# First FFN's second product in groups of 8, 8 and 6 contraction tiles, with packed last units and one more tile by token halves

**Profiler page.** How to read it: one execution, slowest core, us unless ns; L and a number is a source line. 1 busy time by engine, 2 the same in 40 slices (tenths; PEclk the granted TensorE clock), 3 DMA queues, 4 the chain that set the end, 5 groups by cost and what they waited for, 6 DMA issues and landing times.

```text
span 555.5 us, 8688 instructions; the slowest of 8 cores (552.8 to 555.5 us)
## 1 busy us (share of the span) xinstructions
PE 539.2 (97%) x3374; PEld 432.3 (78%) x3374; DVE 347.5 (63%) x505; ACT 250.0 (45%) x467; POOL 100.3 (18%) x69
## 2 busy tenths in 40 slices
PE   9999999999999999999999999999999999999974
PEld 8878889999999999888888889879585766633421
DVE  3859999999999998873773233875671355200001
ACT  5744555666666665851222245554732355110010
POOL 0011454242333331000000000075431200000000
PEclk9999999999999999999999999999999999999999
DMA  8962045242424313527096252499896999999993
GB/s 216 274 225 77 17 136 152 77 153 77 148 81 126 104 44 110 148 96 222 31 338 207 90 197 75 149 278 327 250 281 196 320 335 335 337 313 287 335 335 126
DMA packets 23224, 105.90 MB, mean 191 GB/s; under 512 B 2704, under 2 KB 3088, under 8 KB 17296
## 3 DMA queue, kind: packets, MB, share of 16 engines
q1 hardware_dynamic: 23184, 105.35, 59.9%
HBM read 105.08 MB, written 0.26 MB: 190 GB/s over the span
## 4 chain that ended last, share of the span: by engine, by line
PE 77%; DVE 12%; DMA 6%; issue 3%; ACT 1%; DVEq 0%; POOL 0%; ACTq 0%; POOLq 0%
PE psum L313 20%; PE psum L315 20%; PE psum L314 20%; DMA wring<-w_own 6%; PE psum L1163 5%; PE psum L895 3%; PE psum L1090 2%; PE psum L792 2%; DVE hres L1528 1%; DVE swlo L435 1%; DVE hres L1641 1%; DVE wlo L507 1%; DVE fo L1633 1%; PE psum L593 1%; DVE xl L634 1%
## 5 line engine op out<-in xcount | busy, mean ns | idle before, releaser
L497 ACT ACTIVATE whi<-raw 128x1024 fp32r<-128x1024 f32 x43 | 45.1, 1056 | 71.5 <-PE psum L315 69.9
L313 PE MATMUL psum<-ah,whi 128*128 128x512 f32 (+1 forms) x197 | 72.4, 368 | 0.0
L314 PE MATMUL psum<-al,whi 128*128 128x512 f32 (+1 forms) x197 | 72.2, 366 | 0.0
L315 PE MATMUL psum<-ah,wlo 128*128 128x512 f32 (+1 forms) x197 | 72.2, 366 | 0.0
L313 PE MATMUL psum<-xch_t,swhi 128*128 128x256 f32 x256 | 71.0, 277 | 1.0 <-ACT psum L1235 1.0
L314 PE MATMUL psum<-xcl_t,swhi 128*128 128x256 f32 x256 | 70.8, 277 | 0.0
L315 PE MATMUL psum<-xch_t,swlo 128*128 128x256 f32 x256 | 70.8, 277 | 0.0
L507 DVE TENSOR_TENSOR wlo<-raw,whi 128x1024 fp32r<-128x1024 f32 x36 | 44.0, 1229 | 40.2 <-ACT whi L497 39.8
L313 PE MATMUL psum<-xh,whi 128*128 128x512 f32 (+1 forms) x160 | 58.7, 367 | 1.2 <-DVE xl L634 1.2
L315 PE MATMUL psum<-xh,wlo 128*128 128x512 f32 (+1 forms) x160 | 57.2, 358 | 0.0
L314 PE MATMUL psum<-xl,whi 128*128 128x512 f32 (+1 forms) x160 | 57.2, 357 | 0.0
(11 more groups left out here) (250 smaller groups left out, 1048.2 us busy)
## 6 DMA issues: line engine op xcount, KB each, us to landing
wring<-w_own SPq DMA_DIRECT2D x45, 1024.0 KB, 14.5
raw<-w_ffn SPq DMA_DIRECT2D x32, 512.0 KB, 5.1
stage<-w_pairs SPq DMA_DIRECT2D x32, 512.0 KB, 4.7
wring<-w_own SPq DMA_DIRECT2D x8, 768.0 KB, 17.1
raw<-w_kv SPq DMA_DIRECT2D x11, 512.0 KB, 5.7
wring<-w_own SPq DMA_DIRECT2D x4, 640.0 KB, 10.1
raw<-w_ffn SPq DMA_DIRECT2D x8, 256.0 KB, 6.7
hres<-x_t SPq DMA_DIRECT2D x8, 256.0 KB, 8.3
```

The lines of the kernel that those rows point to most:

```text
L313: e.matmul(dst, lhs_hi, rhs_hi, start=start, stop=False, skip_group_check=True)
L314: e.matmul(dst, lhs_hi, rhs_lo, start=False, stop=False, skip_group_check=True)
L315: return e.matmul(dst, lhs_lo, rhs_hi, start=False, stop=stop, skip_group_check=True)
L497: e.activation(whi[n0 % RING][:], raw[n0 % RING][:], ACT.Copy).then_inc(S["hi_ready"], 1)
```

**Starting point.**

| | before |
|---|---|
| median of 3 runs | 555.16 us (554.8 to 555.53) |
| the profiled execution's own time | 557.24 us |
| its span, slowest core | 555.5 us (all cores 552.8 to 555.5) |
| TensorE busy | 539.2 us, 97% |
| VectorE, ScalarE, GpSimd busy | 63%, 45%, 18% |
| granted TensorE clock | 1.000 on the slowest core |
| HBM read | 105.08 MB, 190 GB/s over the span |
| chain that ended last | PE 77%, DVE 12%, DMA 6%, issue 3% |
| last wait of the chain for own weights | from 511.77 us, 35.10 us long |
| VectorE's `hres` add (L1641) in that chain | 0.33 to 0.43 us near 351 us, 0.87 us at 370.42 us, where GpSimd works |

**Computes.**

```python
def _swiglu(x, w1, w2):
    gate, up = jnp.split(x @ w1, 2, axis=-1)
    return (jax.nn.silu(gate) * up) @ w2
...
        f = _swiglu(_rmsnorm(h, ffn1_pre_w[l]), ffn1_w1[l], ffn1_w2[l])
        h = h + 0.5 * _rmsnorm(f, ffn1_post_w[l])
        m = _token_mixer(_rmsnorm(h, mix_pre_w[l]), ...)
        h = h + _rmsnorm(m, mix_post_w[l])
        f = _swiglu(_rmsnorm(h, ffn2_pre_w[l]), ffn2_w1[l], ffn2_w2[l])
        h = h + 0.5 * _rmsnorm(f, ffn2_post_w[l])
```

**Modification.** The second product's 22 contraction tiles are grouped 8, 8, 6 instead of 8, 7, 7. The last group's eight output tiles, six contraction tiles each, are packed one behind another into six full units, so that two output tiles can begin or end within a unit, and `out_made` counts the ones that end within one. Output tiles 4 to 7 instead of 5 to 7 are computed by token halves. Two banks change places. The first contraction step of output tiles 0 and 1 is put ahead of the last fast product of the first FFN. The sum and the broadcast of the first half's norm are placed earlier within tile 4's second half. VectorE's sums of squares of the second half go to GpSimd, and the last square of each half goes into the column sums as it is. The mixer's third, second and first units lag by 3, 1 and 0 steps instead of 2, 0 and 0. A nineteenth slot takes one own unit; eight own units instead of six are issued before the mixer's units, and nine instead of eight before its fifth. `postm_row` is loaded before the mixer's units.

```diff
-PART = [8, 7, 7]
-PART0 = [0, 8, 15]
+PART = [8, 8, 6]
+PART0 = [0, 8, 16]
...
-W1_UNITS, W2_UNITS = 2 * PLAIN, len(PART) * KD
+W1_UNITS, W2_UNITS = 2 * PLAIN, NJ
...
+LAST = UM - PART[2]
+
+
+def w2_tile(part, m, k):
+    if part < 2:
+        return W1_UNITS + KD * part + m, k
+    i = PART[2] * m + k
+    return LAST + i // KD, i % KD
...
+SHORT_SLOT = SLOTS
...
-SLOT_ORDER = [0, 1, 16, 2, 3, 4, 5, 12, 15, 9, 11, 6, 7, 17, 8, 10, 13, 14]
-SLOT_OF = [n % EARLY_SLOTS if n < EARLY_UNITS else SLOT_ORDER[(n - EARLY_UNITS) % SLOTS] for n in range(len(OWN_UNITS))]
+FIRST_OWN = [0, SHORT_SLOT, 1, 2, 3, 4, 5, 6, 7, 0, 1, 2, 3, 4, 5, 6]
+SLOT_ORDER = [7, 0, 16, 1, 2, 3, 4, 12, 15, 9, 11, 5, 6, 17, 8, 10, 13, 14]
+SLOT_OF = [FIRST_OWN[n] if n < EARLY_UNITS else SLOT_ORDER[(n - EARLY_UNITS) % SLOTS] for n in range(len(OWN_UNITS))]
...
-WHOLE = KD - 3
+WHOLE = KD // 2
...
-AS_IT_IS = (CKV,)
+AS_IT_IS = (POST1, POST1 + 1, CKV)
...
-    F_BANK = [4, 5, 6, 0, 7, 1, 2, 3]
+    F_BANK = [4, 5, 6, 7, 0, 1, 2, 3]
+    BY_UNIT_END = {WHOLE - 1: LAST + 3, KD - 1: UM}
+    BY_OUTPUT = [m for m in range(KD) if m not in BY_UNIT_END]
+
+    def output_done(e, m):
+        if m in BY_UNIT_END:
+            e.wait_ge(S["unit_used"], BY_UNIT_END[m])
+        else:
+            e.wait_ge(S["out_made"], BY_OUTPUT.index(m) + 1)
...
-    LAG = 2
+    LAGS = (0, 1, 3)
...
-                    sp.wait_ge(S["unit_used"], W1_UNITS + KD * (1 + (slot >= 4) + (slot >= 6)))
+                elif slot < EARLY_SLOTS or slot == SHORT_SLOT:
+
+
+                    sp.wait_ge(S["unit_used"], W1_UNITS + KD if slot < 4 else UM if slot == EARLY_SLOTS - 1 else LAST)
...
-            early = iter(range(GATES))
-            part1, part2 = W1_UNITS + KD, W1_UNITS + 2 * KD
+            early = iter([0, 2, 3, 4, 5, 6, 7, 1, *range(8, GATES)])
+            part1 = W1_UNITS + KD
             for n in range(W1_UNITS, UM):
-                if n - RING - 1 in (part1, part1 + 1, part1 + 2, part1 + 3, part2, part2 + 1):
+                if n - RING - 1 in range(part1, part1 + 4) or n == UM - 1:
                     own(next(early))
...
+            for _ in range(3):
+                own(next(early))
+            sp.wait_ge(S["lo_ready"], W1_UNITS + 3 * RING + 2)
+            sp.dma_start(postm_row[:], rows[:, 0, :]).then_inc(S["postm_landed"], 16)
             for n in range(UM, UM + RING):
                 load(sp, wkv[n - UM], n)
 
             for n in range(UM + RING, U_END):
-                for _ in range({UM + RING: 2, UM + RING + 4: GATES - 8}.get(n, 0)):
+                for _ in range({UM + RING: 1, UM + RING + 4: GATES - 9}.get(n, 0)):
                     own(next(early))
                 load(sp, wkv[n - UM], n)
...
-            sp.dma_start(postm_row[:], rows[:, 0, :]).then_inc(S["postm_landed"], 16)
...
-            def second(part, ms, t=slice(0, T), end=True, between=None):
-
-                for k in range(PART[part]):
+            def second(part, ms, t=slice(0, T), end=True, between=None, ks=None):
+
+                for k in ks or range(PART[part]):
                     j = PART0[part] + k
                     pe.wait_ge(S["al_ready"], j + 1)
                     for m in ms:
-                        n0 = W1_UNITS + KD * part + m
-                        if k == 0:
+                        n0, i = w2_tile(part, m, k)
+                        if k == 0 or i == 0:
                             pe.wait_ge(S["lo_ready"], n0 + 1)
-                        hi, lo = tile(n0, k)
+                        hi, lo = tile(n0, i)
                         mm = s3(pe, hi, lo, ah[:, j, t], al[:, j, t], psum[:, F_BANK[m], t], j == 0, j == NJ - 1)
-                        if end and k == PART[part] - 1:
+                        if end and i == KD - 1:
                             mm.then_inc(S["unit_used"], 1)
+                        elif end and j == NJ - 1:
+                            mm.then_inc(S["out_made"], 1)
...
-            second(0, (0, 1))
+            for p, j in STEPS[:-1]:
+                product(p, j)
+            second(0, (0, 1), ks=range(1))
+            product(*STEPS[-1])
+            second(0, (0, 1), ks=range(1, PART[0]))
...
             def first_norm(k):
-                if k == 3:
+                if k == 1:
                     sum_columns(pe, POST1)
-                if k == 6:
+                if k == 5:
                     broadcast(pe, POST1)
...
             for k in range(KD):
-                if k in (0, 2, 4):
-                    m = WHOLE + k // 2
-                    act.wait_ge(S["unit_used"], part2 + m + 1)
+                if k in (0, 1, 3, 5):
+                    m = WHOLE + (k + 1) // 2
+                    output_done(act, m)
                     half_out(act, m, 1)
...
-                    if half == 0 and k in (2, 3):
-                        split_lo(dve, UM + k - 1)
-                    if half == 0 and k in (0, 3, 6):
-                        accumulate(dve, POST1 + 1, k // 3)
+                    if half == 0 and k in (2, 4):
+                        split_lo(dve, UM + k // 2)
...
+            for m in range(WHOLE, KD):
+                accumulate(pool, POST1 + 1, m - WHOLE)
             pool.wait_ge(S["h_ready"], KD)
             pool.wait_ge(S["unit_used"], UM)
```

More of the change, by code:

```diff
@@ L239, in build @@
                + [u + 86016] + [xh_at + 8192 * i for i in range(len(KEY_SLOTS))]
-               + [raw_at + 8192 * i for i in range(len(RAW_SLOTS))] + [xh_at + 24576])
+               + [raw_at + 8192 * i for i in range(len(RAW_SLOTS))] + [xh_at + 24576] + [u + 69632])
     wring = [at(f"wring{i}", [P, OWN_SIZE], F32, a) for i, a in enumerate(slot_at)]
@@ L267, in build @@
     dec = at("dec", [P, RH, TB, OWN], F32, u + 106496)
-    postm_row = at("postm_row", [P, HALF], F32, u + 110592)
+    postm_row = at("postm_row", [P, HALF], F32, u + 110720)
     post2_row = at("post2_row", [P, HALF], F32, dg_at)
@@ L305, in build @@
             "xch_ready xcl_ready pool_sum dve_sum combo_hi combo_lo combo_used seed_p6 seed_p3 seed_p4 gate1_ready "
-            "gate2_ready p5_kept sum_ready low_ready high_ready x_again").split()
+            "gate2_ready p5_kept sum_ready low_ready high_ready x_again out_made").split()
     sems += [f"stage{i}{h}_landed" for i in range(STAGES) for h in range(2)]
-    sems += [f"bank{b}_read" for b in range(8)] + [f"own{i}" for i in range(SLOTS)]
+    sems += [f"bank{b}_read" for b in range(8)] + [f"own{i}" for i in range(SLOTS + 1)]
     S = {n: nc.alloc_semaphore(n) for n in sems}
@@ L685, in own @@
                     sp.wait_ge(S[done], value)
-                elif slot < EARLY_SLOTS:
-                    sp.wait_ge(S["unit_used"], W1_UNITS + KD * (1 + (slot >= 4) + (slot >= 6)))
+                elif slot < EARLY_SLOTS or slot == SHORT_SLOT:
+                    sp.wait_ge(S["unit_used"], W1_UNITS + KD if slot < 4 else UM if slot == EARLY_SLOTS - 1 else LAST)
                 elif slot == VALUE_SLOT:
@@ L758, in mixer_half @@
                 t = HALVES[half]
-                lags = [LAG if half == 0 and c == 2 else 0 for c in range(len(banks))]
+                lags = [LAGS[c] if half == 0 else 0 for c in range(len(banks))]
                 for step in range(KD + max(lags)):
@@ L826, in product @@
                 mm.then_inc(S["combo_used"], 1)
-            for p, j in STEPS:
-                product(p, j)
-            def second(part, ms, t=slice(0, T), end=True, between=None):
-                for k in range(PART[part]):
+            def second(part, ms, t=slice(0, T), end=True, between=None, ks=None):
+                for k in ks or range(PART[part]):
                     j = PART0[part] + k
@@ L846, in second @@
                 return mm
-            second(0, (0, 1))
+            for p, j in STEPS[:-1]:
[3 more added lines that the diff above has]
+            second(0, (0, 1), ks=range(1, PART[0]))
             pe.wait_ge(S["gate1_ready"], NJ - 1 - PLAIN)
             second(0, (2,))
+            pe.wait_ge(S["gate1_ready"], NJ - PLAIN)
+            second(0, (3,))
             pe.wait_ge(S["al_ready"], NJ - 1)
-            second(0, (3,))
+            second(0, (4,))
             pe.wait_ge(S["al_ready"], NJ)
-            for m in range(4, KD):
+            for m in range(5, KD):
                 second(0, (m,))
@@ L1288, in _ @@
                 a_hi(j)
-            part2 = W1_UNITS + 2 * KD
-            for n in range(W1_UNITS + RING, part2 + RING):
+            for n in range(W1_UNITS + RING, LAST + RING):
                 split_hi(act, n)
             for m in range(WHOLE):
-                act.wait_ge(S["unit_used"], part2 + m + 1)
+                output_done(act, m)
                 src = psum[:, F_BANK[m], :]
@@ L1297, in _ @@
                 square(act, POST1, m, src)
-                split_hi(act, part2 + RING + m)
+                if m < 2:
+                    split_hi(act, LAST + RING + m)
+            split_hi(act, UM)
             preload(act, ACT.Sqrt)
@@ L1620, in _ @@
```

(11 more changed lines are left out.)

**Predicted.** TensorE was taken to bound the kernel nearly everywhere, the weight stream only the last stage. Savings of 1.2 + 0.6 - 0.2 = 1.6 us from 555.2 us gave 553.6 us, range 551.5 to 555.5.

**After the run.** The edit hardly moved the run time (-0.48%).

The changed kernel is faster. The ratio of its time to the time before is 0.9952, with a 95% interval of 0.9937 to 0.9967. Its four executions with every core near its full clock took 551.27 to 552.97 us, with a median of 551.8, against a median of 554.6 for the kernel before. By the ratio that is 2.7 us less (1.8 to 3.5 by the interval). The forecast was 553.6 us, 1.6 us less than the 555.2 us that it started from.

What follows compares the result with a forecast made beforehand.

Steps and rivals of the forecast that it cites:

- two waits ahead of the last stage: TensorE's idle time before the mixer's first products, 1.2 us, and for ScalarE's last seed in the first FFN, 0.6 us.
- the stream which sets the end: Last stage: the weight stream sets the pace; TensorE waits for it five times, 6.4 us together.
- 1.2 us for `xl`: Before the mixer's first products: TensorE's wait for VectorE's xl, 1.2 us, was taken as gone.
- 0.6 us for the last of the seeds: First FFN: of up to 1.0 us waiting for ScalarE's seeds, 0.6 is saved by an early piece of the second product.
- Two terms of the sum: The forecast's sum of TensorE's gains and costs held only 1.2 + 0.6 - 0.2 = 1.6 us.
- The price of halves: Second product, tile 4 cut in two: 18 products at about 0.01 us each cost about 0.2 us.
- The earlier own unit: One more own unit ahead of the mixer: looks like 3 us off the ending stream, not credited because of the transfer hole.
- The strongest case against the forecast: VectorE's first-half loop: eight adds slowed beside GpSimd's sums cost 4 us, time 557.6 us; chance of slower 0.15.

**Why the prediction was right.**

The prediction's mechanism was that TensorE loses two waits ahead of the last stage, and that the stream which sets the end starts as much earlier as TensorE does. That is the main cause of the gain, for 1.5 of the 2.7 us; the source of about 1 us more stays open. The work of TensorE between the last fast product with `xcl_b` and the second FFN fell from 254.8 to 253.3 us. With the early contraction step (the second product's first step, put ahead of the first FFN's last fast product) and the earlier sum and broadcast of the norm both undone in the changed kernel, it rose to 255.5 us, and the mean span of the cores at full clock was 551.1 us against 551.3 for the kernel before on the same chip. With only the own units issued as before, it stayed at 253.4 us, and the mean span was 548.8 us. These two kernels differ by the two steps and the order of the own units; 2.1 us of TensorE's work went with 2.3 us of span.

The stream followed TensorE in each kernel. After the hole in the transfers at 410 to 420 us, the first transfer was issued 190.9 us after that fast product in the kernel before, 189.4 in the changed one, 189.5 with the own units as before, 190.1 with the early step alone, and 191.7 with both steps undone (420.7 - 229.0).

- **Which waits can be won.** The prediction counted 1.2 us for `xl` (the low part of the mixer's input, from VectorE) ahead of the mixer's first product and 0.6 us for the last of the seeds that ScalarE puts into PSUM. The chip gave 0.9 us of the first (1.2 to 0.3 in the waits) and 1.1 us over the mixer's first half (10.5 to 9.4 us), and 0.8 us for the seeds: the early step alone, put into the kernel before, took 254.8 us to 254.0 and the mean span from 551.3 to 550.4 us. The prediction gave two reasons for the wait for `xl` to go: four tiles by token halves, and three sums moved from VectorE to GpSimd. These weren't enough. With both kept, and the norm's sum and broadcast put later, the wait was 1.4 us again. What gives VectorE its lead is the time from the norm's broadcast to the mixer's first product, 5.6 us before and with the sum put later, and 6.9 in the changed kernel.
- **What the prediction left out.** Two terms of the sum were missing, and they partly cancel, which is luck. The last square now goes into the column sums as it is, so both half norms have eight small products instead of four, 0.81 us instead of 0.36: 0.9 us lost. And the second half of the mixer's products waits less for the norm, 0.5 us won with its broadcast. So the sum came near (1.6 forecast, 1.5 measured) with two of its terms absent.
- **The price of halves.** The prediction put it at 0.2 us, for 18 products cut in two at 10 ns each. The size came out, but not its two factors. Tile 4 brings 18 cut products, while tiles 5 to 7 lose nine, as their last group has six contraction steps instead of seven: 72 products are cut instead of 63. The second product grew by 0.15 us for nine more, 17 ns each; the mean spacings (0.227 us for 512 columns, 2 x 0.120 for 256) give 13 ns. "TensorE: Matmul & The Clock Gate" of the Trainium skill, section "Back-to-back issue gap", gives N / 2.4 + 2.5 ns as the isolated gap of a matmul of N columns at 2.4 GHz. By that, an estimate from the page, cutting 512 columns in two costs 2.5 ns a product. The trace agrees in the direction only: its price is five to seven times as high.
- **The earlier own unit.** The prediction didn't credit it with the 3 us that 1 MB of the stream is worth, because the transfers have a hole at 410 to 420 us. That was right: with the units issued as before, the mean span was still 2.5 us below the kernel before. The hole is deeper in the changed kernel (share 0.39 instead of 0.63 on the slowest core), but it was as deep with the units issued as before (0.38 to 0.44). In the kernel before with the early contraction step alone it was 0.39 to 0.65, with the old order of loads. So the earlier unit doesn't explain its depth.
- **GpSimd's sums beside VectorE.** The strongest case against the forecast was that they would slow VectorE's residual adds from about 0.35 to 0.87 us each, 4 us in all. They didn't. For the eight adds of the first half, the tile's view gives a minimum, median and maximum of 417, 419 and 426 ns before, and this after, on core 5:

```profile
L1670 DVE TENSOR_TENSOR hres<-hres,fo x8: 409/411/529, 347.3 to 357.3; 128x256 f32<-128x256 f32 x8
```

  One of eight lost 0.1 us. But two of VectorE's `xl` instructions beside GpSimd's sums took 0.64 and 0.78 us, where each took 0.48 before:

```profile
351.09 0.64 DVE L645 SCALAR_TENSOR_TENSOR xl<-hres,gain,xh 128x256 fp32r<-128x256 f32 x1
352.32 0.78 DVE L645 SCALAR_TENSOR_TENSOR xl<-hres,gain,xh 128x256 fp32r<-128x256 f32 x1
```

  VectorE lost 0.6 us in all, where the three sums had taken some 0.34 us each of its time. Of GpSimd's three sums in that stretch, two took 0.74 and 0.75 us. The third took 1.75 us; it began 0.07 us after a VectorE instruction that ran its usual 1.22 us. "SBUF — State Buffer" of the Trainium skill, section "SBUF: two separate sides", says that a GpSimd instruction and a VectorE one with two SBUF inputs share ports, and that the one that starts first holds them for the whole instruction. The trace agrees with that for the sum of 1.75 us.
- **The size.** The ratio says 2.7 us and the prediction 1.6. The interval (1.8 to 3.5) leaves TensorE's 1.5 us just outside. About 1 us more was gained in the changed kernel, in the one with its own units as before (2.5 us in span for 1.4 of TensorE's work), and in the one with both steps undone (0.2 us in span, though TensorE's work grew by 0.7), and not with the early step alone in the kernel before (0.9 for 0.8). The last stage, the second FFN's second product, took 22.2 us in the changed kernel, 21.9 and 21.8 in the two made from it, and 22.5 with the early step alone, so it may hold some 0.5 us of that. Neither of the two steps that were undone nor the order of the own units is its source. Whether it comes from the packed units (1 MB less is read), the banks or the slots was not tried, and stays open. That the time came out further below than forecast is therefore not explained by the forecast's mechanism.

**What to carry to other kernels.**

Where the weights of the last stage stream through buffers that the compute engine frees, a wait removed from that engine far ahead of the stream was worth its full length at the end: 0.8 us gave 0.9, and 2.1 gave 2.3. Loading 1.25 MB more ahead gave nothing that could be measured here, where the transfers have a hole further on and the stream behind it is issued at TensorE's pace; look for such a hole in the DMA share by window before crediting a megabyte. To give a following engine more lead, move what it waits for: the norm's broadcast 1.3 us earlier won 1.1 us, where fewer sums on VectorE and more tiles by halves alone didn't shorten the wait. When an addition is dropped by letting the matmul take another operand, count its products on the engine that bounds the kernel (here 0.45 us a norm).

**What the runs showed that was not expected.**

- The profiled execution of the kernel before had a last stage of 25.5 us, where the same order of loads took 22.5 in another execution, with the stage before it equal within 0.1 us. The two executions differ by 3 us at the end, more than the change brings. From 490 to 520 us the transfers ran at 304 GB/s in the one (mean of its cores), at 319 in the other, and at 323 in the changed kernel. TensorE's stage lengths repeat within 0.1 us on all cores at full clock, and were the better measure.
- Moving the norm was worth 0.2 us more than the list of waits says. Putting its sum and broadcast later raised the wait for `xl` by 1.1 us (0.3 to 1.4) and the mixer's first stretch by 1.3 (6.7 to 8.0 us); in the change itself the wait fell by 0.9 and the mixer's first half by 1.1.
- On the chip where every core's granted clock was 0.90 to 0.98, TensorE waited 0.6 us or less for the stream at the end on core 5 of each kernel that ran there, where core 5 waited 5.2 us in the profile before and 3.2 in the one after.
